# Order of the first transfers in a hybrid encoder block: tokens and weight pieces in turn, MLP loads on another queue

## What was changed

SyncE now issues the token groups and weight pieces in turn up to the fourth token group (`load_tokens(3)`), then the window, the first filter weights, the first decay table, piece 3, the DFT table and the parameters. The gains (34.5 KB) and the MLP's inner weights (three copies of 16 KB instead of one transfer of two and one of one) are issued by ScalarE, ahead of and behind its two loads of before. ScalarE takes the second sine ahead of the window's squares.

```diff
--- before.py
+++ after.py
@@ -330,24 +330,21 @@
 
 
             sp.dma_start(xg_all[:, 0:2, :], x_all_t[:, 0:2, :]).then_inc(first_tokens_landed, 16)
-            gains = slice(COL["g_mix"], PARAM_COLS)
-            sp.dma_start(par[:, gains], params[:, gains]).then_inc(gains_landed, 16)
             sp.dma_start(slots[0][:, 0:PIECE // 2], weights[0][:, 0:PIECE // 2]).then_inc(first_piece_landed, 16)
             sp.dma_start(xg_all[:, 2:4, :], x_all_t[:, 2:4, :]).then_inc(x_landed[0], 16)
             sp.dma_start(slots[0][:, PIECE // 2:PIECE], weights[0][:, PIECE // 2:PIECE]).then_inc(landed[0], 16)
-            sp.dma_start(w_inner_sb[:, 0:2, :], w_inner.rearrange("l k n -> k l n")).then_inc(inner_landed, 16)
-            sp.dma_start(w_inner_sb[:, 2, :], w_inner[1]).then_inc(inner_landed, 16)
             load_tokens(1)
             load_piece(1)
-            load_w_filt(sp, 0)
-            sp.dma_start(xg_win[:, :, :], x_win_t).then_inc(x_win_landed, 16)
             load_tokens(2)
             load_piece(2)
+            load_tokens(3)
+            sp.dma_start(xg_win[:, :, :], x_win_t).then_inc(x_win_landed, 16)
+            load_w_filt(sp, 0)
             load_decay(sp, 0)
-            load_tokens(3)
+            load_piece(3)
             sp.dma_start(dft_sb[:, :, :], dft).then_inc(dft_landed, 16)
             sp.dma_start(par[:, 0:COL["g_mix"]], params[:, 0:COL["g_mix"]]).then_inc(params_landed, 16)
-            for i in range(3, PIECES):
+            for i in range(4, PIECES):
                 load_piece(i)
             for b in range(2):
                 sp.wait_ge(y_done, b + 1)
@@ -478,7 +475,7 @@
                     w, h = w1_sb[:, :], feat[:, :]
                 else:
                     pe.wait_ge(sin_done, layer)
-                    pe.wait_ge(inner_landed, 32)
+                    pe.wait_ge(inner_landed, 48)
                     w, h = w_inner_sb[:, layer - 1, :], hidden[0:MLP, (layer - 1) % 2, 1:S + 1]
                 if layer == 2:
                     n, w = P, w_inner_sb[:, 1:3, :].rearrange("p a b -> p (a b)")
@@ -923,6 +920,8 @@
 
         @block.scalar
         def _(act):
+            inner_copies = 0
+
             def sine(layer):
                 act.wait_ge(angle_done, layer + 1)
                 n = P if layer == 2 else MLP
@@ -988,8 +987,14 @@
                 act.wait_ge(idft_full, c + 1)
                 act.activation(own_tok[c - 2][:, :], ps[:, OWN_BANK[c - 2], :], ACT.Copy).then_inc(own_copied, 1)
 
+            gains = slice(COL["g_mix"], PARAM_COLS)
+            act.dma_start(par[:, gains], params[:, gains]).then_inc(gains_landed, 16)
             act.dma_start(feat[:, :], features).then_inc(mlp_landed, 16)
             act.dma_start(w1_sb[:, :], w1).then_inc(mlp_landed, 16)
+            for l in (0, 1, 1):
+                copy = w_inner_sb[:, inner_copies, :]
+                act.dma_start(copy, w_inner[l]).then_inc(inner_landed, 16)
+                inner_copies += 1
             act.wait_ge(first_tokens_landed, 16)
             act.activation(squares[0][:, 0:2, 0:S], xg_all[:, 0:2, :], ACT.Square).then_inc(first_squared, 1)
             square_tokens(0)
@@ -997,11 +1002,11 @@
             act.wait_ge(constants_set, 2)
             sine(0)
             square_tokens(1)
+            sine(1)
 
             act.wait_ge(x_win_landed, 16)
             square_window(0)
             square_window(1)
-            sine(1)
             square_tokens(2)
             square_window(2)
             square_tokens(3)
```

## What the kernel has to compute

```python
# per layer:
#   h = RMSNorm(x); p = h @ W_in, columns = [Conformer value|gate (2048) | Hyena v, x1, x2 (3072)]
#   Conformer: GLU -> depthwise conv (31) -> LayerNorm -> swish
#   Hyena: short conv (3) -> z = x2 * (h2 * (x1 * (h1 * v))), by FFT with zero padding
#   x += concat(conformer, hyena) @ W_out
#   x += CrossAttention(RMSNorm(x), RMSNorm(mem)), 4 heads
#   x += ConvGLU-FFN(RMSNorm(x)); final RMSNorm
def hyena_filters(length, w1, b1, w_inner, b_inner, w_filt, sin_freq):
    t, z = hyena_position_features(length)
    freq = sin_freq.astype(F32)
    h = jnp.sin(freq * (z @ w1.astype(F32) + b1.astype(F32)))
    for i in range(HYENA_INNER_MLPS):
        h = jnp.sin(freq * (h @ w_inner[i].astype(F32) + b_inner[i].astype(F32)))
    h = (h @ w_filt.astype(F32)).reshape(length, HYENA_ORDER, 2, HYENA_WIDTH)
    ...
```

## Where the time went without the edit

| | |
|---|---|
| timed runs | median 889.68 us of 2 (882.31 and 897.05) |
| profiled execution | 878.99 us, span 877.2 us |
| span of the cores | 870.0 to 877.2 us, granted TensorE clock 0.986 to 0.996 of full speed |
| busy | PE 677.1 us (77%), DVE 219.4 (25%), ACT 96.9 (11%), POOL 55.1 (6%) |
| chain that ended last | DMA 59%, PE 30%, DVE 7%; `slot<-weights` alone 57% |
| DMA | 277.17 MB; by fortieths of the span (21.9 us each) 215, 332, 306, 249, 287, 321, 343 GB/s, and 326 to 344 GB/s in nearly all of the last half |

### One profiled run, no edit

The page is one execution under the profiler, slowest core; times in us unless marked ns, Lnnn a source line. Parts: engine busy times, 40 slices in busy tenths (PEclk is TensorE's granted clock), DMA queues, the critical chain, the costliest instruction groups (busy, mean ns, idle before and its releaser), DMA issues.

```text
span 877.2 us, 6892 instructions; the slowest of 8 cores (870.0 to 877.2 us)
## 1 busy us (share of the span) xinstructions
PE 677.1 (77%) x2944; PEld 290.1 (33%) x2944; DVE 219.4 (25%) x276; ACT 96.9 (11%) x151; POOL 55.1 (6%) x53
## 2 busy tenths in 40 slices
PE   5899999999899978799866666666666666666665
PEld 4677333877433333463221111111111111111111
DVE  3577763778761011210010000000000000000001
ACT  2212312011304201010010010000000000000010
POOL 0623201040200000010000000000000000000000
PEclk9999999999999999999999999999999999999999
DMA  8998999968799999999999999999999999999993
GB/s 215 332 306 249 287 321 343 342 219 263 232 304 326 344 339 341 325 338 338 341 335 336 338 342 334 333 343 341 335 334 338 342 337 331 337 344 338 333 338 126
DMA packets 40279, 277.17 MB, mean 316 GB/s; under 512 B 5015, under 2 KB 5048, under 8 KB 7736
## 3 DMA queue, kind: packets, MB, share of 16 engines
q1 hardware_dynamic: 38576, 269.34, 91.9%
q0 software_dynamic: 1584, 7.34, 3.1%
q10 hardware_dynamic: 88, 0.04, 0.0%
HBM read 276.44 MB, written 0.26 MB: 315 GB/s over the span
## 4 chain that ended last, share of the span: by engine, by line
DMA 59%; PE 30%; DVE 7%; issue 1%; SPq 1%; ACT 1%; DVEq 0%
DMA slot<-weights 57%; PE ps L506 7%; PE ps L458 7%; PE ps L469 4%; PE ps L587 3%; DMA xg_all<-x_all_t 2%; PE ps L552 2%; PE ps L853 2%; PE ps L813 2%; PE ps L540 1%; DVE xg_win L1321 1%; PE ps L642 1%; PE ps L625 1%; DVE tap_product L1301 1%; PE ps L679 0%
## 5 line engine op out<-in xcount | busy, mean ns | idle before, releaser
L469 PE MATMUL ps<-slot,xf_t 128*64 128x512 f32 x704 | 171.9, 610 | 97.6 <-DMA slot<-weights 97.5
L458 PE MATMUL ps<-slot,h_ff 128*64 128x512 f32 x352 | 85.2, 604 | 50.3 <-DMA slot<-weights 48.9
L506 PE MATMUL ps<-xg_all,slot 128*128 128x256 f32 x512 | 117.5, 389 | 6.0 <-DMA slot<-weights 3.7
L469 PEld LDWEIGHTS ps<-slot,xf_t 128*64 128x64 f32 x704 | 44.0, 137 | 218.3 <-DMA slot<-weights 146.7
L506 PEld LDWEIGHTS ps<-xg_all,slot 128*128 128x128 f32 x512 | 98.8, 195 | 26.2 <-issue 8.0
L458 PEld LDWEIGHTS ps<-slot,h_ff 128*64 128x64 f32 x352 | 22.3, 136 | 112.6 <-DMA slot<-weights 67.4
L1500 DVE TENSOR_TENSOR ffn_product<-ps,par 128x384 f32<-128x384 f32 x11 | 6.1, 557 | 190.3 <-PE ps L901 190.3
L1511 DVE TENSOR_TENSOR h_ff<-ps,gate_silu 128x128 f32<-128x128 f32 x11 | 3.2, 293 | 180.7 <-ACT gate_silu L1133 180.7
L1127 ACT ACTIVATE gate_val<-ps,rstd_masked 128x512 f32<-128x512 f32 x11 | 7.6, 687 | 364.9 <-PE ps L469 364.9
L458 PE MATMUL ps<-slot,o_t 128*64 128x512 f32 x128 | 30.1, 601 | 10.6 <-DMA slot<-weights 10.6
L458 PE MATMUL ps<-slot,q_t 128*64 128x512 f32 x128 | 29.8, 599 | 7.3 <-DMA slot<-weights 5.7
(11 more groups left out here) (193 smaller groups left out, 540.8 us busy)
## 6 DMA issues: line engine op xcount, KB each, us to landing
slot<-weights SPq DMA_DIRECT2D x251, 1024.0 KB, 33.2
mem_sb<-mem_n POOLq DMA_DIRECT2D x1, 2048.0 KB, 16.4
xg_all<-x_all_t SPq DMA_DIRECT2D x3, 512.0 KB, 15.4
w_filt_sb<-w_filt POOLq DMA_DIRECT2D x6, 256.0 KB, 8.8
slot<-weights SPq DMA_DIRECT2D x2, 512.0 KB, 7.7
decay_sb<-decay SPq DMA_DIRECT2D x1, 1024.0 KB, 18.8
skip_sb<-skip POOLq DMA_DIRECT2D x4, 256.0 KB, 9.4
decay_sb<-decay POOLq DMA_DIRECT2D x1, 1024.0 KB, 8.3
```

The costliest lines, as they stand in the source:

```text
L458: mm = pe.matmul(ps[rows(g), banks + b, :], stationary, w[:, c:c + HALF], start=start, stop=stop)
L469: mm = pe.matmul(ps[rows(g), bank, :], stationaries(k, g), w[:, c:c + HALF], start=start and k == 0, stop=stop and k == 1)
L506: mm = pe.matmul(ps[:, bank + t // 2, (t % 2) * S:(t % 2 + 1) * S], w[:, c:c + P], xg_all[:, 4 * q + k, :], start=(q == 0 and k == 0 and t ...
```

## Measured

Slower: a run takes 0.69% more time than it did.

The changed kernel is slower: 889.10 us median of 11 runs (lowest 886.84) against 883.44 us of 10 runs of the kernel before (lowest 880.89), a ratio of 1.0069 with a 95% interval of 1.0053 to 1.0084. Each kernel has some runs that are a few per cent longer at a lower granted clock; every ratio in this document leaves them out, and the medians without them, 882.2 and 888.2 us, differ by 6.1 us. The profiled execution took 886.84 us; its slowest core spans 885.0 us, 7.8 us more than in the profile of before.

What follows compares the result with a forecast made beforehand. The prediction took the last half as bound by the weight stream (DMA engines 97% busy). A front moved by -2 to +2 us summed to -1 us against 879 and 882 us; it predicted 885 us, range 875 to 895.

Steps and rivals of the forecast that it cites:

- front: The kernel's early part, before the stretch bound by the weight stream; predicted to move by -2 to +2 us.
- the sum itself: Whole kernel: predicted -1 us, against 879 us of the profiled execution and 882 us of the lower timed one.
- the path from the window to the third projection: In the front: squared window, GpSimd's fold, squares, then gained tokens lead to the third projection; 8.2 us as before.
- the way to a slower end: Window lands 4 us late or more, decay and piece 3 late behind it; 4 us carried to the end, 893 us.
- the term for the window's landing: In the front: 1.5 MB more ahead costs 4.5 to 7 us, less 3.5 us of issuing; lands 1 to 3.5 us later.
- what comes back behind the third projection: Between third and fourth projections: last tokens and early second sine cost nothing more; 9.1 us instead of 9.9, returning 1 to 2 us.
- one for one to the end: What the front gives is handed on to the end about one for one, as the early chain frees the slots.
- the second projection's wait for piece 1: In the front: TensorE's 3.38 us wait at 20.19 us should go, turning into a longer wait ahead of the third projection.

Runs made afterwards that it cites:

- the last two experiments: Changed kernel with window, gains and inner weights moved back: ratio 1.0002; kernel before with only gains and inner weights moved to ScalarE's queue: ratio 1.0042.

## Review

### Why the prediction was wrong

The prediction forecast a front moved by -2 to +2 us, a whole 1 us shorter, and 885 us in a range of 875 to 895. The change lost 6.1 us (ratio 1.0069, interval 1.0053 to 1.0084; medians of all runs 883.44 and 889.10 us). The absolute time lies inside the range by the range's width alone: the sum itself gave 878 to 881 us, and 885 us lies between that and the 889.68 us of the two runs known then. The direction missed, beyond the interval.

**The main cause.** The window of 64 tokens lands later, and the third projection step waits for it although it doesn't read it. ScalarE takes squares in program order, window before the third token group; GpSimd's fold frees the buffer; VectorE gains the tokens after their squares. The window's squares started at 28.5 us instead of 22.0 on the mean of the cores, the third projection at 36.6 instead of 30.2, the fourth at 47.6 instead of 41.0. With the window alone moved back behind piece 1 (where it landed at 19.2 us) the changed kernel took 1.0006 of the time before (0.9985 to 1.0027); with the window alone moved behind piece 2 the kernel before took 1.0046 (1.0024 to 1.0068). With ScalarE's wait for it taken away (squares of a constant instead of the window's) and all transfers left as changed, the ratio fell to 1.0023 (1.0005 to 1.0042).

**Right: the path from the window to the third projection.** The prediction named this chain, from the window over the fold and the gains to the third projection, and put 8.2 us from landing to start as before. It was 8.2 us again on the slowest core (29.71 to 37.88 us). It also named the way to a slower end: a window 4 us late or more, 4 us carried to the end. That happened, with 6 us.

**Wrong: the term for the window's landing, 1 to 3.5 us.** This is the step that failed. It was 4.5 to 7 us for 1.5 MB more ahead of the window, less 3.5 us of issuing that would leave SyncE's queue; measured were 6.0 us on the slowest core and 6.5 us on the mean. The runs take the two parts apart. The bytes alone cost 3.9 us (kernel before with only the window moved: landing at 25.9 instead of 22.0 us) to 4.9 us (changed kernel with the small loads back on SyncE's queue: 26.9). Taking the small loads off SyncE's queue gave nothing back; it put the landing from 26.9 to 28.5 us, 1.6 us later (one execution each; the cores lie at 25.8 to 28.2 and 26.8 to 29.8 us). So the subtraction was the fault. The queue's own timeline on the slowest core shows what became of the issuing. Before:

```profile
2.15 0.43 SPq L336 DMA_DIRECT2D xg_all<-x_all_t  x1
2.62 0.43 SPq L337 DMA_DIRECT2D slot<-weights  x1
3.10 0.72 SPq L338 DMA_DIRECT2D w_inner_sb<-w_inner  x1
3.85 2.43 SPq L339 DMA_DIRECT2D w_inner_sb<-w_inner  x1
6.33 0.59 SPq L329 DMA_DIRECT2D xg_all<-x_all_t  x1
...
8.89 0.67 SPq L343 DMA_DIRECT2D xg_win<-x_win_t  x1
```

After:

```profile
2.14 1.63 SPq L335 DMA_DIRECT2D slot<-weights  x1
3.81 1.48 SPq L329 DMA_DIRECT2D xg_all<-x_all_t  x1
5.33 2.12 SPq L326 DMA_DIRECT2D slot<-weights  x1
7.49 0.69 SPq L329 DMA_DIRECT2D xg_all<-x_all_t  x1
```

The 2.43 us that an issue of 16 KB held the queue were not the cost of that transfer. With it gone, the large transfers at the same place in time took 1.63, 1.48 and 2.12 us to issue instead of 0.43 to 0.59, and the window was issued at 9.61 us, 0.7 us later than before. On six of the eight cores that half piece took 0.43 us as before, and the hold came at piece 1, 3.9 to 4.6 us on four of them. On the mean of the cores moving the loads did bring the window's issue forward, by 1.1 us (10.1 to 9.0 us), and it landed later all the same. From 10 us on the DMA engines were busy throughout (98% and more on every core), which left an earlier issue little to give; why the landing came 1.6 us later no run shows.

**Wrong: the sum itself.** By the prediction's own terms a window 1 to 3.5 us late, with the same 8.2 us behind it, makes the third projection 1 to 3.5 us late and not 1 to 2; and 9.1 us in place of 9.9 us behind it return 0.8 us and not 1 to 2. Added up, that is a front 0.2 to 2.7 us later: the terms pointed to a slower kernel, and the forecast of 1 us less did not follow from them.

**Wrong: what comes back behind the third projection, 1 to 2 us.** The prediction let only 9.1 us stand between the third and the fourth projection where 9.9 were. On the slowest core it was 11.3 us, on the mean of the cores 11.0 against 10.8. Last tokens and second sine no longer held this stretch, as foreseen, but TensorE's clock had fallen during the long idle time. The stretches after, from the end of the MLP layer behind the second projection (us; busy us of PE, PEld, DVE, ACT, POOL; PEclk, DMA share, GB/s):

```profile
28.70:37.80 9.10, 0.00 (x0) 0.00 (x0) 3.95 (x5) 3.45 (x6) 7.27 (x7) 0.69 1.02 364
37.80:42.50 4.70, 4.62 (x11) 3.75 (x12) 4.70 (x5) 0.00 (x0) 4.46 (x5) 0.50 1.01 298
42.50:47.20 4.70, 4.70 (x22) 3.88 (x21) 2.05 (x6) 1.70 (x2) 2.11 (x4) 1.00 0.97 311
```

After 9.1 us without a matmul the granted clock was 0.50 (1.2 GHz) in the first half of the third projection, which got through 11 matmuls where the second half, at 1.00 (2.4 GHz), got through 22. The step took 9.42 us instead of 7.14: 2.3 us, more than was to come back. In the kernel before, on the same core, the clock stood at 1.00 there after 2.2 us of idle time. Four of the other cores had paid part of this already (about 8.8 us for the step), so on the mean of the cores it grew by 1.1 us, from 8.0 to 9.1, which ate what the early tokens and sine gave back. The Trainium skill's page "TensorE: Matmul & The Clock Gate", section "What's actually happening", names two states of the clock gate, 1.2 GHz when idle and 2.4 GHz when busy; this stretch agrees, with 0.50 and 1.00 (the 0.69 of the idle stretch is the mean over the fall within it).

**Missed: a price for the loads on ScalarE.** The prediction took the move of the small loads as pure gain on SyncE's side. On the slowest core ScalarE was held for 5.28 us by issuing the three copies of inner weights (4.8 us on the mean, 1.95 to 6.15 over the cores), and its first square began at 8.80 us instead of 4.00. The MLP's first weights, now third in that queue, were awaited until 10.24 us instead of 6.13, and with them TensorE, which runs the MLP's first layer first. In the changed kernel most of this was hidden, for the late window came after it: with the loads put back alone the fourth projection started at 46.0 us instead of 47.6, and the ratio stayed at 1.0073 (1.0041 to 1.0106). It came to light where the window was early: with the window moved back but the loads left, the fourth projection still started 2.3 us after that of before, and the chain began with 9.4 us of waiting for 8 KB of MLP weights. With both put back it started at 41.1 us on another chip; there the kernel before with only the loads moved started it at 43.0 and took 1.0042 (1.0005 to 1.0079) of the time before.

**Missed: a price for the early second sine.** The prediction counted it as a gain only. It stands ahead of the window's squares now, so whatever makes the first MLP layer and the first projection late makes these squares late too. With the window moved back the window landed at 19.2 us, 2.8 us earlier than in the kernel before, and its squares still began at 24.5 us, 2.5 us later, right behind that sine. How much the sine's old place would have saved is open, as no run changed it alone.

On the small loads, the Trainium skill's page "DMA: Bandwidth & Descriptors", section "Issuing engines are not separate DMA queues", states that transfers of all issuing engines share the same 16 DMA engines and that a second issuer saves only issue time; the traces fit this, as those 8 KB took 9.4 us while SyncE's megabytes ran, and the issue time saved for the window was 1.1 us on the mean, at 4.8 us of ScalarE's.

**Right: one for one to the end.** The fourth projection started 6.6 us later and the time grew by 6.1 us. With the window alone moved in the kernel before it was 4.5 us and 4.1 us (0.46% of 883.4). Smaller moves are not resolved: with the window moved back the fourth projection was 2.3 us late and the time 0.5 us longer (-1.3 to 2.4 us). The way there is the 60 to 80 us stretch: SyncE's queue waited for slots, the DMA engines were 54% busy instead of 88% on the slowest core (74% instead of 87% on the mean), and what wasn't moved then is missing to the end.

**Right on one core only: the second projection's wait for piece 1.** The prediction let these 3.38 us go, and on the slowest core they did. That step started at 20.87 us instead of 20.19, since the first one now ended later, but it ran 7.17 us instead of 8.86, as the clock no longer fell in it, and ended 1.0 us earlier. On the other seven cores the kernel before had no such wait (0.5 us between the first two steps), and on the mean the second projection started at 21.7 us instead of 19.5. Even the gain on the one core ended in the wait for the window. No token group was what the third step waited for, so putting them ahead of the window gained nothing there.

### What to carry to other kernels

The order in which the main engine reads its operands is not the order in which transfers are needed: follow each step's wait back through all helper engines, their program order and their shared buffers, and load first what stands at its far end. Time that an issue holds a queue is not to be counted as that transfer's own price, as here the next ones took it over; count the bytes ahead first. Check a wait that is to be removed on all cores, since one core's trace may show a wait that the others don't have. Small loads moved to a compute engine's queue hold that engine and may land late; to issue the one awaited first ahead of the others is the obvious remedy, which no run here tried. And add a sum's terms up once more before its sign is believed.

### What the runs showed of the hardware

- The time that an issue holds its queue is not fixed by the transfer: a half piece of 512 KB took 0.43 us to issue on six cores of the changed kernel and 1.63 to 1.67 us on two, at 2.1 us in all of them; three issues of 16 KB on ScalarE's queue took 1.95 to 6.15 us together over the eight cores.
- A transfer of 8 KB issued by ScalarE at 1.9 us landed after 9.4 us, with another queue's large transfers under way and 67 KB ahead of it in its own queue; issued at 1.39 us behind 33 KB, in the kernel before, it was there after 4.7 us.
- A gap of 9.1 us in TensorE's work was followed by 4.7 us at half the clock, worth 2.3 us of the next step; after a gap of 2.2 us on the same core there was none.
- On the chip of the last two experiments TensorE ran at a granted clock between these two: 0.81 from 20 to 26 us and from 42 to 50 us on core 1, with TensorE busy throughout both stretches, in the kernel with the window and the small loads moved back.
